# Conformer row read-back: four DMA issues a chunk moved from SyncE's queue to ScalarE's

## The diff under test

The write to DRAM stays with SyncE, which no longer waits for it. Its semaphore becomes one for each of the two buffers. The four reads of chunk c are issued by ScalarE, after its cast of slab 2c+6 (turn n = 2c+3), and those of the last chunk after the loop, ahead of the move of chunk 5's result.

```diff
-        z_written = sem("z_written")
+        z_written = [sem("z_written_0"), sem("z_written_1")]
@@ SyncE, before the load of slab 2c+7
                         sp.wait_ge(glu_ready, c + 1)
                         if c >= 2:
                             sp.wait_ge(taps_done, c - 1)
-                        sp.dma_start(z_d[c % 2], z_ext[:, c, 0:ZROWS]).then_inc(z_written, 16)
-                        sp.wait_ge(z_written, 16 * (c + 1))
-                        rows = z_d[c % 2].rearrange("(s i) w -> i s w", s=SIDES)
-                        for t in range(SIDES):
-                            sp.dma_start(z_rep[c % 2][SIDE * t:SIDE * t + SIDE, :, 0:min(ZREP, ZROWS - t)],
-                                         rows[:, :, t:t + min(ZREP, ZROWS - t)]).then_inc(z_landed[c % 2], 16)
+                        sp.dma_start(z_d[c % 2], z_ext[:, c, 0:ZROWS]).then_inc(z_written[c % 2], 16)
@@ ScalarE
+            def fetch_rows(c):
+
+                act.wait_ge(z_written[c % 2], 16 * (c // 2 + 1))
+                if c >= 2:
+                    act.wait_ge(taps_done, c - 1)
+                rows = z_d[c % 2].rearrange("(s i) w -> i s w", s=SIDES)
+                for t in range(SIDES):
+                    act.dma_start(z_rep[c % 2][SIDE * t:SIDE * t + SIDE, :, 0:min(ZREP, ZROWS - t)],
+                                  rows[:, :, t:t + min(ZREP, ZROWS - t)]).then_inc(z_landed[c % 2], 16)
@@ ScalarE, layer 1
                     for n in range(IN_N):
                         split(base + IN0 + n + LEAD)
                         if n % 2:
+                            if n >= 3:
+                                fetch_rows((n - 3) // 2)
                             continue
                         if n >= 6:
                             conv_out(n // 2 - 3)
@@
+                    fetch_rows(CH - 1)
                     conv_out(CH - 3)
                     for c in range(CH):
```

## What the kernel has to compute

```python
def conformer_mixer(xn, conv_buf, w_pw1, b_pw1, dw_w, dw_b, ln_g, ln_b, w_pw2, b_pw2):
    p = xn @ w_pw1 + b_pw1
    z = p[..., :D_CONV] * jax.nn.sigmoid(p[..., D_CONV:])
    z_ext = jnp.concatenate([conv_buf.astype(z.dtype), z], axis=1)
    c = causal_depthwise(z_ext, dw_w, dw_b)          # 31 taps, one filter per channel
    c = jax.nn.silu(layernorm(c, ln_g, ln_b))
    y = c @ w_pw2 + b_pw2
    return y, z_ext[:, -(CONF_CONV_W - 1):]
```

## The kernel as it stood

| | value |
|---|---|
| median of 3 runs | 2023.22 us (2022.54 to 2027.11) |
| profiled execution, own time | 2022.35 us |
| its span | 2020.5 us |
| PE busy | 1971.2 us (98%) |
| DVE busy | 1575.2 us (78%) |
| ACT busy | 921.2 us (46%) |
| POOL busy | 790.0 us (39%) |
| DMA, mean over the span | 195 GB/s |
| PE busy in 1025 to 1050 us, granted clock | 20.35 of 25 us, 0.93 |
| PE busy in 1050 to 1075 us, granted clock | 25.00 of 25 us, 1.00 |

### One profiled run, no edit

One profiled execution on the slowest core, in us unless ns is written; L12 is line 12 of the kernel. 1 busy time (PEld: TensorE's weight loads), 2 busy tenths in 40 slices (PEclk: granted clock), 3 DMA queues, 4 the chain that ended last, 5 costly groups with the idle time before them and its releaser, 6 DMA issues.

```text
span 2020.5 us, 35892 instructions
## 1 busy us (share of the span) xinstructions
PE 1971.2 (98%) x14170; PEld 1806.1 (89%) x14170; DVE 1575.2 (78%) x2801; ACT 921.2 (46%) x1514; POOL 790.0 (39%) x502
## 2 busy tenths in 40 slices
PE   8999999999999999998999999999999999999998
PEld 7899999999889988887877999999998899888886
DVE  7877998787666677986786889987876666778885
ACT  5654454444443444443533655544344434444443
POOL 1005018778750054642100060187787500546420
PEclk8999999999999999999999999999999999999999
DMA  6585457776765557997454435566667655578972
GB/s 228 209 297 175 159 167 159 159 156 159 183 184 163 178 192 264 323 321 253 167 162 139 146 132 165 169 155 160 161 152 190 180 167 179 191 264 320 315 251 97
DMA packets 175894, 393.52 MB, mean 195 GB/s; under 512 B 60784, under 2 KB 88688, under 8 KB 173424
## 3 DMA queue, kind: packets, MB, share of 16 engines
q1 hardware_dynamic: 123696, 338.53, 50.3%
q0 software_dynamic: 49152, 33.75, 10.7%
q10 hardware_dynamic: 2880, 18.96, 2.4%
HBM read 366.44 MB, written 24.71 MB: 194 GB/s over the span
## 4 chain that ended last, share of the span: by engine, by line
PE 82%; DVE 9%; DMA 4%; issue 2%; ACT 2%; SPq 1%; ACTq 0%; DVEq 0%
PE ps L964 16%; PE ps L966 16%; PE ps L965 16%; PE ps L995 9%; PE ps L996 9%; PE ps L997 9%; DMA land<-stream_dram 4%; PE ps L1058 2%; DVE w_lo L1564 2%; PE ps L1070 1%; ACT w_hi L652 1%; PE ps L1041 1%; DVE hidden L1795 1%; DVE hidden L1585 1%; DVE hidden L1576 1%
## 5 line engine op out<-in xcount | busy, mean ns | idle before, releaser
L1564 DVE TENSOR_TENSOR w_lo<-land,w_hi 128x1024 fp32r<-128x1024 f32 x562 | 686.5, 1222 | 288.1 <-ACT w_hi L652 287.2
L964 PE MATMUL ps<-act_hi,w_hi 128*128 128x288 f32 x2688 | 811.4, 302 | 15.7 <-DVE act_lo L1306 5.9
L652 ACT CAST w_hi<-land 128x1024 fp32r<-128x1024 f32 x592 | 621.7, 1050 | 439.4 <-PE ps L997 295.3
L965 PE MATMUL ps<-act_hi,w_lo 128*128 128x288 f32 x2688 | 798.7, 297 | 0.0
L966 PE MATMUL ps<-act_lo,w_hi 128*128 128x288 f32 x2688 | 795.9, 296 | 0.0
L586 POOL DMA_INDIRECT gates_d<-rstd x256 | 460.8, 1800 | 326.5 <-DVE rstd L1723 195.7
L964 PEld LDWEIGHTS ps<-act_hi,w_hi 128*128 128x128 f32 x2688 | 508.9, 189 | 23.4 <-issue 12.8
L966 PEld LDWEIGHTS ps<-act_lo,w_hi 128*128 128x128 f32 x2688 | 511.1, 190 | 0.0
L965 PEld LDWEIGHTS ps<-act_hi,w_lo 128*128 128x128 f32 x2688 | 509.8, 190 | 0.7
L995 PE MATMUL ps<-w_hi,g_hi 128*128 128x512 f32 x1024 | 404.1, 395 | 8.9 <-DVE g_lo L1875 8.9
L996 PE MATMUL ps<-w_lo,g_hi 128*128 128x512 f32 x1024 | 400.5, 391 | 0.0
(11 more groups left out here) (223 smaller groups left out, 1344.0 us busy)
## 6 DMA issues: line engine op xcount, KB each, us to landing
land<-stream_dram SPq DMA_DIRECT2D x592, 512.0 KB
gates_d<-hidden ACTq DMA_DIRECT2D x16, 1024.0 KB, 5.8
work<-gates_d SPq DMA_DIRECT2D x96, 128.0 KB, 4.5
act_d<-smp_stage SPq DMA_DIRECT2D x64, 64.0 KB
gates_d<-rstd POOLq DMA_INDIRECT x256
hidden<-z_d SPq DMA_DIRECT2D x24, 142.0 KB, 2.9
hidden<-stream_dram,smp_idx POOLq DMA_INDIRECT x128, 5.8
x<-x_dram SPq DMA_DIRECT2D x4, 288.0 KB, 6.7
```

Source lines behind the costliest of these rows:

```text
L652: nc.scalar.copy(w_hi[:, m, :], land[:, n % LANDS, :]).then_inc(w_hi_ready, 1)
L964: nc.tensor.matmul(out, w_hi[:, slot, wsl], hi, start=start, stop=False)
L965: nc.tensor.matmul(out, w_lo[:, slot, wsl], hi, start=False, stop=False)
L1564: V.tensor_tensor(w_lo[:, k, :], land[:, n % LANDS, :], w_hi[:, k, :].bitcast(F32), ALU.subtract).then_inc(lo_by_dve, 1)
```

## Expected

TensorE was taken to bound the stretch, so what counts is when each chunk's rows land; 3.5 (chunk 0) + 0.5 (chunks 1 to 5) + 2.1 (chunk 6) = 6.1 us on 2023.2 gave 2029.3 us, 8 in 10 between 2025.5 and 2033.5.

## Timing with the edit

Run time stayed within half a per cent, up by 0.26%.

The kernel after the change takes 2028.03 us (median of 19 runs, 2024.84 to 2031.52) against 2023.22 us before (19 runs, 2017.21 to 2028.59): ratio 1.0026, 95% interval 1.0019 to 1.0034. It is slower by about 5 us.

A forecast was written before the change was run, and what follows sets the result against it.

The forecast's parts named there:

- Chunk 0, forecast +3.5 us: Start of chunk 0's products on TensorE: later reads, partly offset by shorter landing, delay it 3 to 4 us, say +3.5.
- the reads wait for the end of the cast ahead of them: Chunk 0 on ScalarE: reads follow the cast starting at 1027.84, taking 1.03 us, so start near 1028.9, 4.0 us later.
- A shorter landing: Chunk 0's reads: time from last issue to landing, up to 4.0 us before, may shorten towards the median of 2.9.
- Chunks 1 to 5, forecast +0.5 us: Chunks 1 to 5: reads land about when products start (chunk 3: 1062.5 against 1062.44), costing about +0.5 us in all.
- The freed slab loads: Slab loads no longer behind SyncE's wait and four issues (1.75 us a chunk): given nothing, as TensorE waited for no slab.
- Chunk 6, forecast +2.1 us: Chunk 6's products: no projection stands between, so reads landing at 1092.0 delay the start from 1089.81 by +2.1 us.
- the 4.65 forecast: Chunk 6's reads: 1.75 us of issues plus 2.9 us to land, counted from the cast's end at 1087.32.
- Chunk 7, forecast as lying inside chunk 6's 2 us: Chunk 7's reads wait for a late write anyway; ScalarE's squares are delayed about 1 us, inside the same 2 us.
- The sum forecast: Whole kernel: 3.5 + 0.5 + 2.1 = 6.1 us added to 2023.2.
- Nothing behind it absorbs it: After the delays: none of the 6.1 us is absorbed later, as TensorE is 98% busy.

## Afterwards

### Why the prediction was right, and which of its terms missed

The forecast was 2029.3 us (2025.5 to 2033.5), slower with a chance of 0.77; measured were 2028.03 us. That the total came out well is in part luck: two terms were too large, one was left out, and the slower clock behind a stop had no term. The main cause: the four reads of a chunk are issued later, at the place that ScalarE's program gives them, and TensorE, 98% busy, stands still longer at chunk 0 and newly at chunk 6, and by the same program order at the sums of squares. With only the reads of chunks 0, 6 and 7 given back to SyncE, behind its wait, the kernel took 2023.69 us (ratio 1.0009 to the kernel before, 0.9997 to 1.002). That at chunk 0 it is the late issue, and not the slab loads that now run ahead, is read from the trace: the last read landed 3.21 us after its issue, no later than the 3.88 before. The conformer took 109.27 us instead of 104.81, and of the 4.46 us 2.0 lie at chunk 0, 1.1 at chunk 6 and 1.2 at the squares.

- *Chunk 0, forecast +3.5 us, measured +2.0: over-sized.* The step that failed is that the reads wait for the end of the cast ahead of them in ScalarE's program and so start 4.0 us later. They started 4.69 us after their write instead of 2.04, which is 2.65 us later. The trace shows why: the first issue stands at 1024.97 us, in the middle of the sigmoid of 1024.88 and ahead of the cast of 1025.33. In these rows the issue waited neither for the cast ahead of it nor for the sigmoid ahead of that to end. A shorter landing was foreseen and came, 3.21 us from the last issue instead of 3.88, but is not shown to be the change's: with these reads issued by SyncE in the old order another trace had TensorE start 3.18 us after the last issue, against 4.01 before. With chunk 0's reads alone on ScalarE the stop was 6.71 us and no other appeared.
- *Chunks 1 to 5, forecast +0.5 us, measured 0.* Chunk 1 is hidden by chunk 0. The stop there delays TensorE, while the next sigmoid, and the reads behind it, come when VectorE is ready. The freed slab loads, for which the forecast had nothing, came earlier as well: the cast that had waited 3.28 us for its slab followed at 1026.86 us, and the next sigmoid came 1.94 us earlier in the conformer. With chunks 0, 6 and 7 back on SyncE, chunk 1's products did wait, 1.38 us.
- *Chunk 6, forecast +2.1 us, measured a stop of 1.05 us.* The reasoning was right, that no projection covers these reads; the size was off by the same overlap of issue and cast. The first issue stands at 1085.56 us and the cast at 1085.86; the products started 4.94 us behind that issue, near the 4.65 forecast.
- *Chunk 7, forecast as lying inside chunk 6's 2 us: wrong.* ScalarE stood before chunk 7's reads until their write, which starts when VectorE has the last chunk's rows, had landed, and then issued four DMAs; it moved chunk 5's result, with the squares behind it, 89.8 us into the conformer instead of 79.3. TensorE waited 1.18 us for them on top of chunk 6's stop. With these reads put behind the squares, chunk 6's products to chunk 7's took 7.67 us instead of 9.12.

The sum forecast was 6.1 us; the conformer lost 4.46. The terms for chunks 0 and 6 were over-sized by 1.5 and 1.0 us, that for chunks 1 to 5 by 0.5, and the 1.2 us at the squares were left out. The slower clock behind chunk 0 cost 0.08 us more than before in this trace (11.53 us from chunk 0's products to chunk 1's, 11.45 before), but 0.85 to 1.20 us more in four others with a like stop, so 4.46 us is likely at the low end. "Nothing behind it absorbs it" held within what the runs can show: the ratio of 1.0026 is 5.3 us, with 3.8 to 6.9 inside its interval.

One thing the prediction did not see. Taking SyncE's wait away lets two slab loads of 512 KB out 0.37 us behind the write. In the change as measured they do little harm at chunk 0, because the reads come 4.3 us behind them (landing 3.21 us). But once the reads are made early they meet them. With the reads moved ahead of the sigmoid, 2.26 us after the write, and chunk 7's behind the squares, chunk 0's last read took 5.27 us to land, and the kernel stayed at 2026.2 us (ratio 1.0022). With the slab loads also held until the first read had landed, it fell to 3.08 us and the kernel was level with the one before (2024.31 us, ratio 1.0003, 0.9994 to 1.0012), every read still on ScalarE's queue. And with all issues left to SyncE and only the slab loads put ahead of the reads, it was 2028.62 us (ratio 1.0025). So two things each delay chunk 0's products by some 2 us, and they don't add up: late reads, or early reads behind slab loads. The wait that looked like waste in the kernel before was what kept the DMA engines free for the reads.

The Trainium skill, DMA: Bandwidth & Descriptors, section "Issuing engines are not separate DMA queues", says that DMAs issued by the scalar, sync or gpsimd engine run on the same 16 DMA engines, and that issuing from several saves only the sequencer's time. The traces agree: behind the slab loads the last read took 5.27 us to land from ScalarE's queue and 5.72 us from SyncE's, and with the loads held 3.08 us.

Open stays why stops of like length at chunk 0 cost between 1.3 and 2.5 us more through the slower clock behind them, and what a hold of the slab load behind chunk 7's write would give; neither was tried. Nor was a hold of the slab loads with the reads left late, which would part the two causes by a run and not by the trace.

### What to carry to other kernels

When a wait is taken off a queue, ask what that queue issues next and which transfers it will run beside: here the reads on the critical path were protected by the order of issues, not by the queue they were on. When issues move to a compute engine, look for the waits that stand around them in its program, both those that delay the issues and the work that the issues then hold up. Where a stage has a first stop that covers the next chunks, repairing it uncovers them (here chunk 1), so such terms are measured one by one and not added.

### What the runs showed of the hardware

- ScalarE's DMA issues run beside its arithmetic: three issues took 1.42 us from 1025.34 us on, while the cast ran from 1025.33 to 1026.36 us. What comes behind them waits for the issuing: the next cast started at 1026.86 us, after 0.50 us of idle time.
- The first of a chunk's DMA issues began 0.36 us ahead of the cast that stands before it in ScalarE's program (1024.97 and 1025.33 us).
- TensorE's granted clock fell in each stop at chunk 0 or right behind it, before the change too. In the kernel after it was 0.70 in the stretch of 1024 to 1028 us (no product in it), 0.50 from 1028 to 1032 us, the 1.2 GHz level, and 0.95 in the next 4 us. The 64 products of chunk 0 took 5.00 us there against 3.66 at the full clock, 4.92 before the change, and 6.14, 5.79, 5.86 and 5.99 us in runs with like stops of 6.35 to 6.71 us. From chunk 0's products to chunk 1's are 11.45 us before the change and 11.53 after, and up to 12.65 in the other runs (a stop at chunk 1 taken off), where the same work takes 10.18 us between chunks 3 and 4 at the full clock (1072.20 less 1062.02). So the price of a stop of 3.8 to 6.7 us beside its own length was 1.3 to 2.5 us, and stops of like length differ by over 1 us in it. Behind the stops of 1.05 and 1.18 us at chunk 6 and the squares the clock was 1.00 and the products took 3.66 us.
